# Attention part of a hybrid encoder layer: side tiles stored from ScalarE's queue, whole-row loads, later zero fills, part of the late rotation moved forward

### What does this kernel compute?

```python
q = apply_rope(rmsnorm(q, q_norm), cos, sin)
k = apply_rope(rmsnorm(k, k_norm), cos, sin)
attn = window_attention(q, k, v, attn_sink.reshape(N_KV_HEADS, Q_PER_KV))
a_out = attn @ w_out_attn
ssm = ssd_branch(z, xbc, dt_f, dt_b, conv_w, conv_b, a_log_fwd, a_log_bwd,
                 dt_bias_fwd, dt_bias_bwd, d_skip, ssm_norm)
s_out = ssm @ w_out_ssm
merged = jax.nn.sigmoid(gate_a) * a_out + jax.nn.sigmoid(gate_s) * s_out
x = x + merged @ w_o
x = x + hier_moe(rmsnorm(x, norm_ffn), ...)
# apply_rope: concatenate([x1 * c - x2 * s, x2 * c + x1 * s])
```

### What does the change do?

Every side tile is stored from ScalarE's DMA queue, after ScalarE has rounded the next weight piece, and no longer from the sync queue. Keys, queries and their swapped copies are loaded in whole rows of 768 tokens, not once per sequence; the order of loads is now keys, queries (two halves by tile), swapped keys, values, swapped queries. The four zero fills of 1.5 MB go out with the last four weight pieces (4 to 7), before with pieces 2 to 5. On VectorE both key rotations come ahead of the query rotation of the first sequence, and two of the four late query portions follow it in the first part, one ahead of the second mean and one behind it; the other two stay in groups 0 and 1.

```diff
--- before.py
+++ after.py
@@ -1085,8 +1085,8 @@
         attnT = core.mergedT
         q_sw = core.mergedT
         late_in, gain_in, v_in = sem("att_late_in"), sem("att_gain_in"), sem("att_v_in")
-        k_in, k_sw_in, q_in, q_sw_in = (
-            [sem(f"att_{n}_in{s}") for s in range(2)] for n in ("k", "k_sw", "q", "q_sw"))
+        k_in, k_sw_in, q_sw_in = (sem(f"att_{n}_in") for n in ("k", "k_sw", "q_sw"))
+        q_in = [sem(f"att_q_in{u}") for u in range(2)]
         sq_ok, mean_mm, mean_ok, root_ok, rstd_ok = (
             sem("qkv_sq_ok"), sem("qkv_mean_mm"), sem("qkv_mean_ok"), sem("qkv_root_ok"),
             sem("qkv_rstd_ok"))
@@ -1115,27 +1115,18 @@
                 q_rows = core.projected[0:HQ * HD, :].rearrange("(n p) t -> p n t", p=P)
                 v_rows = core.projected[HQ * HD + HKV * HD:HQ * HD + 2 * HKV * HD, :].rearrange("(n p) t -> p n t", p=P)
 
-                def raw(s):
-                    for half in range(2):
-                        sp.dma_start(core.k_both[half * HD:(half + 1) * HD, :, by_sequence(s)],
-                                     k_rows[:, :, by_sequence(s)]).then_inc(k_in[s], 16)
-                    sp.dma_start(core.qk[:, :, by_sequence(s)], q_rows[:, :, by_sequence(s)]).then_inc(q_in[s], 16)
-
-                def swapped(s):
-                    for at in range(0, P, HALF):
-                        sp.dma_start(k_sw[at:at + HALF, :, by_sequence(s)],
-                                     k_rows[(at % HD) ^ HALF:((at % HD) ^ HALF) + HALF, :, by_sequence(s)])\
-                            .then_inc(k_sw_in[s], 16)
-                    for at in range(0, P, HALF):
-                        sp.dma_start(q_sw[at:at + HALF, :, by_sequence(s)],
-                                     q_rows[at ^ HALF:(at ^ HALF) + HALF, :, by_sequence(s)])\
-                            .then_inc(q_sw_in[s], 16)
-
-                raw(0)
-                swapped(0)
+                for half in range(2):
+                    sp.dma_start(core.k_both[half * HD:(half + 1) * HD, :, :], k_rows).then_inc(k_in, 16)
+                for u in range(2):
+                    tiles = slice(u * NQT // 2, (u + 1) * NQT // 2)
+                    sp.dma_start(core.qk[:, tiles, :], q_rows[:, tiles, :]).then_inc(q_in[u], 16)
+                for at in range(0, P, HALF):
+                    sp.dma_start(k_sw[at:at + HALF, :, :], k_rows[(at % HD) ^ HALF:((at % HD) ^ HALF) + HALF, :, :])\
+                        .then_inc(k_sw_in, 16)
                 sp.dma_start(vx, v_rows).then_inc(v_in, 16)
-                raw(1)
-                swapped(1)
+                for at in range(0, P, HALF):
+                    sp.dma_start(q_sw[at:at + HALF, :, :], q_rows[at ^ HALF:(at ^ HALF) + HALF, :, :])\
+                        .then_inc(q_sw_in, 16)
 
                 def zeros(c):
                     rows = core.y_rows[:, c * ZW:(c + 1) * ZW].rearrange("(b p) z -> p b z", p=P)
@@ -1143,12 +1134,9 @@
                         .then_inc(core.zero_out, 16)
 
                 for i in range(ATT_SIDES):
-                    sp.wait_ge(left, 2 * i + 2)
-                    sp.dma_start(core.projected[(SSD_SIDES + i) * P:(SSD_SIDES + i + 1) * P, :], side[i % 2][:, :])\
-                        .then_inc(side_out[i % 2], 16)
                     load_piece(sp, core, ATT_PIECE + 2 * RING + i)
-                    if 2 <= i < 2 + D // ZW:
-                        zeros(i - 2)
+                    if i >= ATT_SIDES - D // ZW:
+                        zeros(i - ATT_SIDES + D // ZW)
                 for u in range(2):
                     sp.wait_ge(side_out[u], 16 * ((ATT_SIDES + 1 - u) // 2))
 
@@ -1291,13 +1279,16 @@
                         .then_inc(left, 1)
                     if s == 1:
                         round_piece(act, core, n + RING)
+                        act.wait_ge(left, 2 * i + 2)
+                        act.dma_start(core.projected[(SSD_SIDES + i) * P:(SSD_SIDES + i + 1) * P, :], side[i % 2][:, :])\
+                            .then_inc(side_out[i % 2], 16)
 
                 def squares(n):
                     kind, s, first, count = SQUARES[n]
                     if kind == "k":
-                        act.wait_ge(k_in[s], 32)
+                        act.wait_ge(k_in, 32)
                     else:
-                        act.wait_ge(q_in[s], 16)
+                        act.wait_ge(q_in[2 * first // NQT], 16)
                     if n >= 2:
                         act.wait_ge(mean_mm, n - 1)
                     act.activation(square[n % 2].rearrange("p (n t) -> p n t", n=count),
@@ -1404,7 +1395,7 @@
                     x, x_sw, x_in = (core.k_both, k_sw, k_sw_in) if kind == "k" else (core.qk, q_sw, q_sw_in)
                     cos, sin = (k_cos, k_sin) if kind == "k" else (core.cos, core.sin)
                     x, x_sw = (v[:, first:first + count, by_sequence(s)] for v in (x, x_sw))
-                    dve.wait_ge(x_in[s], 64)
+                    dve.wait_ge(x_in, 64)
                     dve.tensor_tensor(x_sw, x_sw, over(sin, count, s), ALU.mult)
                     dve.wait_ge(sq_ok, squares)
                     dve.tensor_tensor(x, x, over(cos, count, s), ALU.mult)
@@ -1462,11 +1453,12 @@
                 dve.drain()
                 rotated("k", 0, 0, HKV, 1)
                 mean_plus(0)
+                rotated("k", 1, 0, HKV, FIRST_MEANS + 2)
+                refined(0)
                 rotated("q", 0, 0, NQT, FIRST_MEANS).then_inc(q_ok, 1)
-                refined(0)
-                rotated("k", 1, 0, HKV, FIRST_MEANS + 2)
+                rotated("q", 1, 0, 2, FIRST_MEANS + 3).then_inc(q_ok, 1)
                 mean_plus(1)
-                dve.drain()
+                rotated("q", 1, 2, 2, FIRST_MEANS + 4).then_inc(q_ok, 1)
                 for t in tiles_of(0):
                     k_normed(t)
                 refined(1)
@@ -1482,8 +1474,8 @@
                         tops(g + AHEAD)
                     if g + AHEAD - 1 < NGR:
                         normed(g + AHEAD - 1)
-                    if g < LATE_Q:
-                        rotated("q", 1, 2 * g, 2, FIRST_MEANS + 3 + g).then_inc(q_ok, 1)
+                    if g < LATE_Q - 2:
+                        rotated("q", 1, 4 + 2 * g, 2, FIRST_MEANS + 5 + g).then_inc(q_ok, 1)
                     evict(g)
     release_passed(core)
```

### What does the profiler show before the change?

How to read it: one execution, slowest core, us unless ns; L and a number is a source line. 1 busy time by engine, 2 the same in 40 slices (tenths; PEclk the granted TensorE clock), 3 DMA queues, 4 the chain that set the end, 5 groups by cost and what they waited for, 6 DMA issues and landing times.

```text
span 1985.9 us, 25696 instructions
## 1 busy us (share of the span) xinstructions
PE 1774.4 (89%) x9298; PEld 1409.9 (71%) x9298; DVE 1336.8 (67%) x1407; ACT 1011.0 (51%) x1526; POOL 640.3 (32%) x354
## 2 busy tenths in 40 slices
PE   4898998999899998679899898976999999999993
PEld 3777886787788687656588787764677777777772
DVE  2686875884786683387545356225888888888884
ACT  4243534444454342257675422123677777777771
POOL 5157637664764881000044432211011011100100
PEclk7899999999999998679999999987999999999997
DMA  3242433435244349412165473144899999999995
GB/s 114 68 132 75 130 102 104 122 109 147 87 123 126 111 140 222 119 43 102 37 199 165 138 244 117 64 189 165 295 363 377 371 374 362 382 374 370 369 373 202
DMA packets 232827, 382.58 MB, mean 193 GB/s; under 512 B 14944, under 2 KB 180064, under 8 KB 208160
## 3 DMA queue, kind: packets, MB, share of 16 engines
q1 hardware_dynamic: 224800, 367.38, 55.1%
q0 software_dynamic: 7168, 12.60, 1.8%
q10 hardware_dynamic: 768, 1.37, 0.3%
HBM read 338.63 MB, written 55.25 MB: 198 GB/s over the span
## 4 chain that ended last, share of the span: by engine, by line
PE 42%; DVE 2%; DMA 2%; issue 2%; ACT 1%; POOL 1%; DVEq 0%; SPq 0%; ACTq 0%; POOLq 0%
PE bank L2150 27%; PE bank L181 9%; PE bank L2158 1%; PE bank L1842 1%; PE bank L1843 1%; PE bank L1844 1%; DMA e_raw<-y_rows 1%; PE bank L2177 1%; PE bank L1602 0%; DMA e_x<-h_rows,slot_row 0%; PE bank L1862 0%; PE bank L527 0%; DVE e_w_low L2138 0%; POOL w_w_low L519 0%; DMA ssm_zs<-projected 0%
## 5 line engine op out<-in xcount | busy, mean ns | idle before, releaser
L2138 DVE TENSOR_TENSOR e_w_low<-e_raw,e_w_high 128x2048 fp32r<-128x2048 f32 x190 | 426.5, 2286 | 62.1 <-ACT e_w_high L2134 62.1
L519 POOL TENSOR_TENSOR w_w_low<-w_raw,w_w_high 128x1024 fp32r<-128x1024 f32 x92 | 250.7, 2726 | 464.0 <-ACT w_w_high L514 463.9
L181 PE MATMUL bank<-h_high,w_w_high 128*128 128x256 f32 x960 | 338.0, 352 | 32.1 <-ACT ssd_conv_in L798 16.9
L2134 ACT ACTIVATE e_w_high<-e_raw 128x2048 fp32r<-128x2048 f32 x190 | 349.7, 1914 | 0.0
L181 PE MATMUL bank<-h_low,w_w_high 128*128 128x256 f32 x960 | 328.5, 342 | 0.0
L181 PE MATMUL bank<-h_high,w_w_low 128*128 128x256 f32 x960 | 327.9, 342 | 0.0
L181 PEld LDWEIGHTS bank<-h_high,w_w_high 128*128 128x128 f32 x960 | 187.5, 195 | 67.0 <-issue 30.9
L2150 PE MATMUL bank<-e_w_high,e_xT_high 128*96 128x512 f32 x512 | 207.0, 404 | 3.2 <-DVE e_xT_low L2231 1.6
L2150 PE MATMUL bank<-e_w_high,e_xT_low 128*96 128x512 f32 x512 | 203.7, 398 | 0.0
L2150 PE MATMUL bank<-e_w_low,e_xT_high 128*96 128x512 f32 x512 | 202.4, 395 | 0.0
L942 DVE SCALAR_TENSOR_TENSOR ssd_xc<-ssd_conv_in,ssd_conv_p,ssd_xc 128x774 f32<-128x774 f32 x144 | 194.7, 1352 | 10.8
(11 more groups left out here) (295 smaller groups left out, 3501.0 us busy)
## 6 DMA issues: line engine op xcount, KB each, us to landing
e_raw<-in_w_gate SPq DMA_DIRECT2D x64, 1024.0 KB, 7.3
e_raw<-in_w_up SPq DMA_DIRECT2D x64, 1024.0 KB, 7.5
e_raw<-in_w_down SPq DMA_DIRECT2D x64, 1024.0 KB, 6.7
w_raw<-in_w_in SPq DMA_DIRECT2D x68, 512.0 KB, 4.0
ssd_decays<-decay_sums SPq DMA_DIRECT2D x48, 512.0 KB, 6.6
projected<-ssd_side SPq DMA_DIRECT2D x36, 384.0 KB, 2.4
w_raw<-in_w_out_ssm SPq DMA_DIRECT2D x16, 512.0 KB, 4.1
y_ssd<-ssd_y SPq DMA_DIRECT2D x24, 256.0 KB, 2.4
```

Of the source, the lines that this page charges most:

```text
L181: last = pe.matmul(out, lhs[k][a], rhs[k][b], start=(k == 0 and m == 0), stop=(k == n - 1 and m == 2))
L519: pool.tensor_tensor(self.pair[u].low[:, :, :], self.raw[u][:, :, :], self.pair[u].high[:, :, :].bitcast(F32), ALU.subtract).then_inc(self ...
L2134: act.activation(pair[n].high[:, :], core.raw[c][:, :], ACT.Copy).then_inc(high_ok, 1)
L2138: dve.tensor_tensor(pair[n].low[:, :], core.raw[c][:, :], pair[n].high[:, :].bitcast(F32), ALU.subtract).then_inc(low_ok, 1)
```

### What were the times without the change?

| | before |
|---|---|
| time, median of 3 (us) | 1987.43 (1986.57 to 1991.32) |
| profiled execution: its own time / its span (us) | 1988.05 / 1985.9 |
| busy share of the span: PE, DVE, ACT, POOL | 89%, 67%, 51%, 32% |
| mean granted TensorE clock | 0.936 |
| DMA, mean over the span | 193 GB/s |

### Did it help?

Change in run time: -0.49%.

| | before | after |
|---|---|---|
| time, median of 9 each (us) | 1986.7 (1977.88 to 1991.32) | 1974.18 (1971.08 to 1979.94) |
| ratio after / before | | 0.9951, 95% interval 0.9936 to 0.9967 |
| profiled execution: own time / span (us) | 1988.05 / 1985.9 | 1979.94 / 1978.0 |
| mean granted TensorE clock of it | 0.936 | 0.939 |

The medians lie 12.5 us apart, the ratio stands for 10 us (6.6 to 12.7). The profiled execution of after is the slowest of its nine, so its rows show somewhat less than the usual gain.

The account below looks back on a forecast made before the run. The prediction took ScalarE's 21.6 us wait for a store, then VectorE's pace in the early groups, to bound the kernel; 16 + 5 - 2 = 19 us gave 1968 us, range 1958 to 1981 us.

Parts of the forecast that it names:

- The wait that was to go: ScalarE's 21.6 us before emptying side tile 2, until tile 0's store lands; claimed to go with the store on its own queue.
- The first part, forecast 16 us earlier: Ahead of the groups: second mean at about 811 us, not 828, so groups start near 825 us, 16 us earlier.
- the swapped queries were to land 45 us after the stage's start: Loads ahead of the second mean: last of about 10 MB at 225 GB/s, landing at about 798 us.
- 6.9 us where 9 was put: VectorE ahead of the second mean: rotating the first sequence's queries was put at say 9 us.
- TensorE at a higher clock can feed that: First part: TensorE, at a higher clock, was to keep up with groups starting 16 us earlier.
- The groups, forecast 5 us: Groups 2 and 3, where VectorE is the limit: two portions fewer take off 7.3 us, counted as 5 us.
- The zero fills, forecast a loss of 2 us: Stage's end: the last zero fill, 1.5 MB, goes out ahead of the next stage's loads, costing 2 us.
- the wait for the swapped queries, ahead of the second mean: VectorE in the first part: now waits for the swapped queries, so not all of the 21.6 us is gained.

### Why was the prediction right, and which step failed?

The main cause first: the change takes away a wait of 21.6 us, in which ScalarE could not empty a side tile because the store of an earlier tile stood behind all loads in the sync queue. With that store alone moved to ScalarE's queue, and everything else as before, the kernel took 1965.4 us (ratio 0.9915), more than the whole change's gain (0.9951, 1974.18 us). By these ratios the other edits together give back 7 us of 17. They make the groups some 5 us shorter, as late rotations leave them, but they put waits on loads, and on VectorE's order of work, where the wait for the store had been: the first part took 62.0 us with the store alone and 81.0 us with all edits.

- **The way and the size.** 1968 us was forecast and 1974.18 measured, inside the range of 1958 to 1981: 19 us of gain against 12.5 by the medians and 10 by the ratio. The wait that was to go did go.
- **The first part, forecast 16 us earlier.** The profile shows 7.0 us (88.0 to 81.0 us from the first load to the first group); this is the term that was mis-sized. Two steps failed. First, the swapped queries were to land 45 us after the stage's start, 10 MB at the 225 GB/s of one stretch; VectorE got them after 49.7 us (806.2 less 756.5). The rate was no lower (257 GB/s over these 49.5 us), but 12.7 MB moved in that time, as other transfers share the engines. The rotation made up for part of that, 6.9 us where 9 was put. Second, and more, "TensorE at a higher clock can feed that": VectorE was ready for the second mean at 816.7 us and waited 7.75 us for TensorE, which ran at half clock (0.50) from 801 to 819 us. With the two late query rotations moved back to the groups, TensorE did nearly the same work up to 801 us, but in that profile it then had a clock of 0.97, and the second mean came 7.3 us sooner after the stage's start (60.7 us, not 67.9). Its first part was 72.0 us; the 1.7 us that are left of the difference belong to the rotation moved out from behind the mean.
- **How much of that is typical.** The profiled execution is 5.8 us above its kernel's median, and the nine executions' mean clocks run from 0.939 in the slowest to 0.944 in the fastest. With TensorE's gaps filled by extra matmuls the clock was 1.00 from 785 to 806 us, and the first part took 75.0 us, 13 less than before. So in a usual execution the first part gains between 7 and about 13 us; where in that range isn't shown. The kernel with the gaps filled took 1972.68 us, no clear gain, since VectorE's rotations of the late queries then set the second mean. In the profiles the stage gained 11.6 us and the span 7.9, as the stage began 3.5 us later; why it did isn't known.
- **The groups, forecast 5 us.** Right: 146.0 to 141.4 us, 4.6 us. With the two portions put back the groups took 145.7 us and the ratio was 0.9972.
- **The zero fills, forecast a loss of 2 us.** Not seen: 19.1 us before and 19.4 us after from the end of the groups to the next stage's first transposes.
- **What the forecast didn't weigh.** It took the wait for the swapped queries, ahead of the second mean, as a price of the gain. It is none: the order of before, with the store moved, needs 62.0 us for the first part. With VectorE's new order but the loads left as before, the kernel took 1971.86 us and its first part 76.2 us. VectorE stood 21.7 us for the second sequence's keys, and only then rotated the first sequence's queries and a late portion; it took the second mean 63.2 us after the stage's start, with the store alone after 50.7 us, and each time it came straight to it or waited at most 1.7 us for TensorE. With the loads in whole rows as well, the swapped keys come 30.8 us after the stage's start, not 14.9, and the value transposes start after 34.4 us, not 24.0.
- **How firm this is.** That the store alone suffices is shown, and its interval (0.9895 to 0.9935) only just misses the whole change's (0.9936 to 0.9967). It is not the only edit that gains: with the store in the sync queue again the changed kernel still reached 0.9966, as its wait was 9.0 us and not 21.6 and its groups took 140.4 us. That VectorE's new order can make the loss in the first part by itself is shown in one profile each (62.0 and 76.2 us); in time the two kernels' intervals overlap. Whether the whole-row loads add to the loss isn't shown: with them or without them the ratios were 0.9937 to 0.9951, within each other's intervals.

The Trainium skill, "DMA: Bandwidth & Descriptors", section "Queues, rings and completion order", states that the sync engine and ScalarE each own a row of rings on the same sixteen DMA engines, and that an engine takes turns between the rows it has work for. The traces agree: among the loads of the kernel before, the side stores took up to 20.1 us to land from the sync queue and up to 9.7 us from ScalarE's, and among the whole-row loads up to 26.2 and 9.4 us.

### What carries over to other kernels?

Look at what stands ahead of a store in its queue before tuning the loads: a store that someone waits for belongs in a queue without a backlog, and that one edit was worth more alone than with its companions. When several edits come together, run the smallest one by itself. Fewer and larger loads bring the first consumer its part later (here the swapped keys 30.8 us after the stage's start and not 14.9), and nothing measured here was won by them. And before work is moved ahead of a small result (roots, means), ask which engine's in-order work stands behind that result, and whether the work moved had filled a wait where it was.

### What did the runs show of the hardware?

- In two profiles with nearly the same work on every engine up to 801 us (TensorE busy for 12.9 and 12.7 of the 16 us before), TensorE then had a granted clock of 0.50, that is 1.2 GHz, for 18 us in one, and of 0.97 in the other, nearly all of it at 2.4 GHz (67 and 134 matmuls). This moved the second mean by 7.3 us, in a stage of about 220 us, and no edit had asked for it. They are profiles of two kernels, with and without two rotations that VectorE does later. The page "TensorE: Matmul & The Clock Gate" of the Trainium skill, section "Part 1: The HAM clock gate (the "warmup" mystery)", says of the clock's release that it varies from run to run of the same kernel. These profiles fit that, and show it in the middle of a kernel.
- Key, query and value loads of the stage kept the DMA engines full for about 50 us whatever the size of their rows: the last swapped query came 49.7 us after the first load with rows of 3 KB, and before, with rows of 1 and 2 KB, a store queued behind them had landed after 52.5 us (805.4 less 753.0).
- A queue's backlog delays a store twice. Behind the loads in the sync queue it was issued 32.4 us after the stage's start and took 20.1 us to land; from ScalarE's queue, among the same loads, it was issued after 11.7 us and took 9.7 us.
